# Gate stage: VectorE makes the normed input's low parts from PSUM and its full copies from high and low parts

### What is the reference?

```python
x = x + rmsnorm(mix, post_mix_norm[l])
h = rmsnorm(x, pre_ffn_norm[l])
f = (jax.nn.silu(h @ ffn_w_gate[l]) * (h @ ffn_w_up[l])) @ ffn_w_down[l]
x = x + rmsnorm(f, post_ffn_norm[l])
```

### What does the change do?

GpSimd's subtractions and TensorE's waits for them go. VectorE writes the low part straight from PSUM with its helper `low`, in place of the full copy, and makes the full copy later as high + low, in three new items `full`. The second half's row norms and residuals stand behind the first half's norm, and the second spill of x1 (`load` 7) behind the second half's squares. The evictions of the first two up units come earlier in the list.

```diff
-    s += tk("wo", (1, 0, 1), (1, 1, 1), (1, 2, 1), (1, 3, 1)) + [("rows", (0, 1))]
+    s += tk("wo", (1, 0, 1), (1, 1, 1), (1, 2, 1), (1, 3, 1))
     begin([("gate", 0), ("gate", 1)],
-          [("norm", (1, 0)), ("load", 6), ("load", 7), ("nsq", (1, 1))],
-          [("norm", (1, 1)), ("csum", 1), ("comb", 1)])
-    s += [("csum", 0), ("comb", 0), ("csum", 2), ("comb", 2), ("csum", 4), ("csum", 3), ("unit", by["up", 0]), ("unit", by["up", 1]), ("comb", 3), ("comb", 4)]
+          [("norm", (1, 0)), ("load", 6), ("rows", (0, 1)), ("resid", (0, 1)), ("nsq", (1, 1)), ("load", 7)],
+          [("norm", (1, 1)), ("full", 0), ("csum", 1), ("comb", 1)])
+    s += [("full", 1), ("csum", 0), ("comb", 0), ("full", 2), ("csum", 2), ("comb", 2), ("unit", by["up", 0]), ("csum", 4), ("unit", by["up", 1]), ("csum", 3), ("comb", 3), ("comb", 4)]
...
-                elif kind == "norm" and j[0] == 1:
-                    t = slice(512 * j[1], 512 * j[1] + 512)
-                    for k in range(KD):
-                        side_consumed(pool, (it, k))
-                        step(gp.tensor_tensor(hT[1][:, k, t], hfull[:, k, t], hT[0][:, k, t], ALU.subtract), "low_ready")
...
-                        if kd == ("gate", 0):
-                            pe.wait_ge(N["low_ready"], 8 * hf + k + 1)
...
+                elif kind == "full":
+                    t = slice(512 * (j > 0), 512 * (j > 0) + 512)
+                    for k in (range(8), range(4, 8), range(4))[j]:
+                        step(v.tensor_tensor(hfull[:, k, t], hT[0][:, k, t], hT[1][:, k, t], ALU.add))
...
-                        if stage == 1:
-                            hi_count[0] += 1
-                            dve.wait_ge(N["hi_ready"], hi_count[0])
-                            step.frees(v.tensor_scalar(hfull[:, k, t], b[:], cols[:, g0:g0 + 1], None, ALU.mult), (it, k))
-                        else:
-                            low(hT[1][:, k, t], b[:], hT[0][:, k, t], (it, k), cols[:, g0:g0 + 1])
-                        if stage == 1 and hf == 0 and k % 2:
-                            residual(stage - 1, 4 + k // 2)
+                        low(hT[1][:, k, t], b[:], hT[0][:, k, t], (it, k), cols[:, g0:g0 + 1])
```

More of the change, by code:

```diff
@@ L727, in build_program @@
             "ln_sq", "c2_w", "c2_s", "c2_hi", "c2_lo", "idr_ready", "quad_ready",
-            "low_ready", "acc_gained", "comb_sum", "comb_add", "comb_hi", "comb_lo", "w_sum", "w_quarter_hi", "t_copied", "sg_ready", "f_made", "tok_used", "ob_sq", "ob_gained")}
+            "acc_gained", "comb_sum", "comb_add", "comb_hi", "comb_lo", "w_sum", "w_quarter_hi", "t_copied", "sg_ready", "f_made", "tok_used", "ob_sq", "ob_gained")}
         z_out = [sem(f"z_out{i}") for i in range(2)]
@@ L890, in comb_of @@
             return (x, y, op) + ((b21, mul_operand(5, k)) if q == 3 else (b12, mul_operand(6, k)))
-        def comb_source(eng, q, k):
-            side_consumed(eng, (("norm", (1, int(q != 1))), k + 4 * (q != 4)))
         def comb_low(eng, q, k):
@@ L2522, in _ @@
                         last_gain(j[1] - 1)
+                elif kind == "full":
+                    t = slice(512 * (j > 0), 512 * (j > 0) + 512)
+                    for k in (range(8), range(4, 8), range(4))[j]:
+                        step(v.tensor_tensor(hfull[:, k, t], hT[0][:, k, t], hT[1][:, k, t], ALU.add))
                 elif kind == "csum" and j in (0, 1, 3):
                     for k in range(4):
-                        comb_source(dve, j, k)
                         x, y, op, dst, _ = comb_of(j, k)
```

### What did one profiled run look like?

How to read it: one execution, slowest core, us unless ns; L and a number is a source line. 1 busy time by engine, 2 the same in 40 slices (tenths; PEclk the granted TensorE clock), 3 DMA queues, 4 the chain that set the end, 5 groups by cost and what they waited for, 6 DMA issues and landing times. The chain is left out here.

```text
span 2194.4 us, 30026 instructions
## 1 busy us (share of the span) xinstructions
PE 2090.3 (95%) x10677; PEld 1758.4 (80%) x10685; DVE 1292.7 (59%) x1872; ACT 952.3 (43%) x1691; POOL 991.6 (45%) x723
## 2 busy tenths in 40 slices
PE   7999999889998999999999988989999999999997
PEld 7888878778786788888888867768888888887886
DVE  4443604867347734434379797789997865225532
ACT  4333215556224434343455654248884445444011
POOL 2333433534246688888840302210002468885344
PEclk9999999989999999999999999999999999999999
DMA  5233412453612112222254434210001111333331
GB/s 164 77 102 105 149 49 49 73 121 54 158 58 91 30 54 68 77 68 77 68 163 145 144 98 129 92 30 1 1 1 35 39 28 50 116 96 106 106 125 77
DMA packets 185892, 179.49 MB, mean 82 GB/s; under 512 B 27556, under 2 KB 147088, under 8 KB 184336
## 3 DMA queue, kind: packets, MB, share of 16 engines
q1 hardware_dynamic: 157568, 107.51, 16.9%
q10 hardware_dynamic: 19216, 46.99, 5.8%
q0 software_dynamic: 8960, 23.07, 4.8%
HBM read 150.81 MB, written 49.81 MB: 91 GB/s over the span
## 5 line engine op out<-in xcount | busy, mean ns | idle before, releaser
L1222 POOL TENSOR_SCALAR w_hi<-w_raw 128x1024 fp32r<-128x1024 f32 x67 | 76.3, 1139 | 465.1 <-issue 309.2
L1364 PE MATMUL gemm<-h_hi,w_hi 128*128 128x512 f32 x688 | 272.9, 397 | 4.5 <-POOL h_lo L1276 4.5
L1366 PE MATMUL gemm<-h_hi,w_lo 128*128 128x512 f32 x688 | 269.2, 391 | 0.0
L1365 PE MATMUL gemm<-h_lo,w_hi 128*128 128x512 f32 x688 | 269.0, 391 | 0.0
L968 POOL TENSOR_TENSOR w_lo<-wsum,w_hi 128x512 fp32r<-128x512 f32 x160 | 214.2, 1339 | 100.8 <-ACT w_hi L1841 92.8
L1841 ACT ACTIVATE w_hi<-wsum 128x512 fp32r<-128x512 f32 x171 | 108.2, 633 | 181.9 <-POOL wsum L959 93.6
L968 POOL TENSOR_TENSOR w_lo<-w_raw,w_hi 128x512 fp32r<-128x512 f32 x86 | 118.0, 1372 | 137.8 <-ACT w_hi L1841 133.4
L1225 POOL TENSOR_TENSOR w_lo<-w_raw,w_hi 128x1024 fp32r<-128x1024 f32 x67 | 166.2, 2481 | 5.6
L1446 PE MATMUL gemm<-h_hi,w_hi 128*128 128x512 f32 x416 | 162.0, 389 | 0.0
L1447 PE MATMUL gemm<-h_lo,w_hi 128*128 128x512 f32 x416 | 161.9, 389 | 0.0
L1448 PE MATMUL gemm<-h_hi,w_lo 128*128 128x512 f32 x416 | 161.9, 389 | 0.0
(11 more groups left out here) (494 smaller groups left out, 5414.5 us busy)
## 6 DMA issues: line engine op xcount, KB each, us to landing
w_raw<-in_w_in SPq DMA_DIRECT2D x60, 512.0 KB, 4.0
down_sums<-in_ffn_w_down POOLq DMA_DIRECT2D x24, 768.0 KB, 7.3
w_raw<-in_ffn_w_gate SPq DMA_DIRECT2D x22, 512.0 KB, 4.1
w_raw<-in_ffn_w_up SPq DMA_DIRECT2D x22, 512.0 KB, 4.1
w_raw<-down_sums SPq DMA_DIRECT2D x44, 256.0 KB, 2.7
w_raw<-in_ffn_w_down SPq DMA_DIRECT2D x44, 256.0 KB, 3.0
w_raw<-in_w_out SPq DMA_DIRECT2D x16, 512.0 KB, 3.8
sig_spill<-quad ACTq DMA_DIRECT2D x5, 1024.0 KB, 3.9
```

Source lines behind the costliest of these rows:

```text
L1222: gp.tensor_scalar(hi[:], raw[key % 4][:], 1.0, 0.0, ALU.mult, ALU.add).then_inc(pool_hi, 1)
L1364: mm(o, hi[:, k, m], act[0][:, k, t], start=k == 0, stop=False)
L1365: mm(o, hi[:, k, m], act[1][:, k, t], start=False, stop=False)
L1366: last = mm(o, lo[:, k, m], act[0][:, k, t], start=False, stop=k == kt - 1)
```

### What were the times without the change?

| | |
|---|---|
| median of 3 runs | 2194.05 us (2193.5 to 2198.15) |
| the profiled execution | 2196.55 us, span 2194.4 us |
| TensorE busy | 2090.3 us, 95% |
| VectorE busy | 1292.7 us, 59% |
| ScalarE busy | 952.3 us, 43% |
| GpSimd busy | 991.6 us, 45% |
| granted TensorE clock, mean | 0.978 |

### Faster or slower?

The edit hardly moved the run time (+0.23%).

The changed kernel takes 2199.48 us, the median of ten runs (2196.62 to 2201.89), against 2193.78 for the kernel before on the same footing. The ratio is 1.0023, with a 95% interval of 1.0016 to 1.0031: slower by about 5 us (3.5 to 6.8).

A forecast was written before the change was run, and what follows sets the result against it. VectorE's chain was taken to feed TensorE around the gate stage: +11.5 - 2.7 - 3 - 3 = +2.8 us, less 0.7 slack and 0 to 4 for low parts, so about no change: 2194.5 us, between 2187 and 2201.

The forecast's parts named there:

- TensorE gains room at the gate units but hands it back waiting: Gate units: TensorE no longer waits for GpSimd's sixteen subtractions (about 21 us), but waits later instead; about no change overall.
- The fifth multiplication after the first merged one needs the bank that VectorE's first product eviction frees: First merged gate pair: that multiplication depends on VectorE's product eviction, which started at 745.2 us before the change.
- faster residuals: Second half's residuals on VectorE: 1.97 us each beside GpSimd would fall towards 1.28, saving 2.7 us over four.
- squares that start sooner: Second half's norm: the squares no longer queue behind the second spill, saving about 3 us.
- faster first sums: VectorE's first sums, 1.5 us in the median against 0.69 alone, lose their GpSimd rival, saving about 3 us.
- slack at product 5's bank: Bank freed by VectorE's first product eviction: some 0.7 us of slack would absorb part of the longer chain.
- faster low parts: VectorE's last eight low parts, 12.58 us before, would meet GpSimd less often, saving 0 to 4 us.
- Additions: Sixteen additions moved to VectorE, at the uncontended 0.69 us plus issue, would add about 11.5 us to its chain.
- The norm's earlier end: VectorE would leave the norm near 689 us, not 694.5, through shorter residuals (2.7) and earlier squares (about 3).
- its clock may fall in the new gaps, worth a microsecond or two: TensorE's clock may drop in its new waiting gaps around the gate stage, costing a microsecond or two.
- The strongest way to the other side: GpSimd, held back by ScalarE's weight copies, leaves most low parts at 0.69; chain some 7 us shorter, 2186 us; faster: 0.27.

### Why was the prediction right, and what it sized wrongly?

The prediction was 2194.5 us, between 2187 and 2201, with about no change as the likeliest case (0.48) and 0.25 for slower by over 0.2%. Measured were 2199.48 us and a ratio of 1.0023 (1.0016 to 1.0031): inside the range, 5 us above the figure, and just beyond the 0.2% that it called no change.

**The main cause.** The change takes sixteen subtractions off GpSimd, which TensorE waited for only in the gate units, early in the stage, and puts sixteen additions on VectorE, whose sums, low parts and evictions set when the first merged products can run. In the trace these additions take 8.61 + 2.87 + 2.87 = 14.35 us of a chain that pauses once, for 0.56 us, between the end of the norm and the first product eviction. With them left out (the sums made of the high parts alone) the kernel took 2189.53 us, a ratio of 0.9977 to before (0.9967 to 0.9987); with the same additions made by GpSimd, 2194.47 us, a ratio of 0.9995 (0.9987 to 1.0004). At like mean granted clock (0.979 or 0.980) the changed kernel is still the slowest by 5 us or more: 2196.6 to 2199.3 us, against 2189.6 to 2191.5 without the additions and 2190.8 and 2191.0 with them on GpSimd. So the additions on VectorE are the loss, and without them the rest of the change gains about 5 us.

**"TensorE gains room at the gate units but hands it back waiting": right.** The second halves of the two gate units ended at 699.4 us, but TensorE then stood idle for 8.24 us until ScalarE evicted the first, and for 3.45 us before product 4 of the first merged pair. With ScalarE's evictions put earlier, the 8.24 us went and 9.1 us of waits stood before products 0, 1 and 4; the time was 2198.13 us, not clear of the changed kernel's 2199.48 by the noise. A wait of 8 us that is followed by a later wait on the same chain is not 8 us to be had.

**"The fifth multiplication after the first merged one needs the bank that VectorE's first product eviction frees": half right.** That is product 5. In the changed kernel the wait that came last was one product earlier, for the low part of product 4's weight, which waited for ScalarE, which waited for VectorE's last sums. When that weight was made earlier, product 4 started without a wait, and product 5 waited 6.47 us, until 0.1 us after VectorE's eviction; the kernel took 2202.45 us, no faster. Both waits hang on the same chain.

**The sum, term by term.** Over the stage, from an event that the change does not touch to the last eviction of the first pair, the trace lost 4.2 us (93.74 before, 97.96 after). The forecast was 11.5 for the additions, less 2.7 for faster residuals, 3 for squares that start sooner and 3 for faster first sums, so +2.8, less 0.7 of slack at product 5's bank, less 0 to 4 for faster low parts: +0.1 in the middle.

- Additions: 11.5 forecast, 14.35 measured. Two of the first eight ran beside GpSimd's split of the up weights, and those eight took 8.61 us in place of 5.8.
- The first sums, free of GpSimd's subtractions: 3 forecast. The first four gained 0.5 (6.1 to 5.6 us), for the same reason, and the next four 3.8 (6.6 to 2.8). The last eight low parts gained 3.9 (12.58 to 8.65). Not in the forecast were a gain of 1.9 in the first four low parts, a gain of 1.1 and a loss of 3.5 in the sums of the last two groups, and a wait of 0.56 for TensorE. Together with the additions this makes 7.1 us net from the end of the norm to the first product eviction. The forecast's terms for that stretch (11.5 - 3, less 0 to 4) gave 4.5 to 8.5. That the net falls inside is in part luck, as terms that were missed have both signs.
- The norm's earlier end: 5.7 forecast (2.7 from the residuals, about 3 from the squares), 3.5 measured. The residuals were right: 7.84 us for four beside GpSimd, 5.25 without. So were the squares, in the main: VectorE's wait for them fell from 5.25 us to 1.35 (neither part was tested alone). The diagonals for the second half's transposing products (rows of x times the diagonals) were ready 5.7 us earlier, as forecast: 684.91 - 658.64 = 26.27 before, 678.34 - 657.75 = 20.59 after. What failed is that TensorE's clock was left out of the sum: TensorE had been idle for 3.58 us before the second half's transposing products, the mean granted clock from 670 to 685 us was 0.77 of the full 2.4 GHz, so part of it at 1.2, and the 64 products took 10.02 us where they had taken 7.30 at the full clock.
- Slack at the bank: 0.7 forecast to the good, 0.6 measured to the bad, since product 4 started late and its first matmuls ran at the lower clock (0.80 and 0.63 us each in place of 0.39). From its first matmul to that of product 5 it is 4.32 us after and 2.72 before. By TensorE's rows, 1.6 of the stage's 4.2 us lie there, and the other 2.6 in product 4's later start (745.68 - 657.75 = 87.93 us from the mark against 743.95 - 658.64 = 85.31).

Against the middle of the forecast the stage is 4.1 us longer: 0.6 of it from the end of the norm to the first product eviction, 2.2 in the norm and 1.3 at the bank. The step that failed is thus "its clock may fall in the new gaps, worth a microsecond or two": it was said and then not added. The slower transposing products alone took 2.7 us more, and the slower start of product 4 1.6. Timelines, the diagonals, the transposing products and the first matmuls of products 4 and 5; first the kernel before, ScalarE and TensorE:

```profile
684.07 0.84 ACT L1780 ACTIVATE diag<-con,rs 128x128 f32<-128x128 f32 x2 [2.55 <-DVE rs L2265]
...
685.56 7.30 PE L1486 MATMUL side<-diag,x 128*128 128x128 f32 x64
...
743.95 0.39 PE L1446 MATMUL gemm<-h_hi,w_hi 128*128 128x512 f32 x1
...
746.67 0.39 PE L1446 MATMUL gemm<-h_hi,w_hi 128*128 128x512 f32 x1
```

The changed kernel, where product 4 starts at 745.68 after a wait of 3.45 us:

```profile
677.51 0.83 ACT L1769 ACTIVATE diag<-con,rs 128x128 f32<-128x128 f32 x2 [2.55 <-DVE rs L2254]
...
678.45 10.02 PE L1475 MATMUL side<-diag,x 128*128 128x128 f32 x64 [3.58 <-DVE diag L2556]
...
750.00 0.39 PE L1435 MATMUL gemm<-h_hi,w_hi 128*128 128x512 f32 x1
```

Views of the granted clock in windows of 15 us (columns: window, length, TensorE busy with its instructions, granted clock, DMA share, GB/s), first the changed kernel, then the kernel before, where the transposing products lie in the second window:

```profile
670.00:685.00 15.00, 11.43 (x57) 0.77 0.41 163
...
745.00:760.00 15.00, 14.32 (x57) 0.89 0.26 71
```

```profile
670.00:685.00 15.00, 12.70 (x40) 0.77 0.70 280
685.00:700.00 15.00, 13.15 (x89) 1.00 0.00 1
```

The kernel before had its low-clock stretch while TensorE worked on the first half's gate units, which ended only 0.7 us after the diagonals for the transposing products were ready (685.56 against 684.91), so little of it told; the changed kernel had one on the transposing products, which VectorE's chain waits for.

**The strongest way to the other side** was that GpSimd, held back by ScalarE's later copies, would leave VectorE's last low parts at 0.69 us and bring 2186 us. They did get shorter, 12.58 to 8.65 us, but the last four sums, at 6.36 us in place of 2.87, met GpSimd instead and gave 3.5 of those 3.9 us back. By its own sum that way was also worth less than stated: all eight at 0.69 us and issue save 6.8 us, and 2.8 - 0.7 - 6.8 is -4.7, so some 2189 us and not 2186.

**The order of the up units** was at most a small gain: with their evictions put back behind the last sums, the kernel took 2202.30 us, a ratio of 1.0030 (1.0018 to 1.0041) that does not stand clear of the changed kernel's, and the stage 2.9 us longer, as TensorE then waited 5.71 us for the first up unit's bank. VectorE's first product eviction came 2.0 us earlier there, so that eviction alone does not set the end of the stage.

### What carries over to other kernels?

Before work is moved from one engine to another, look at which engine's chain ends the stage, not at which engine TensorE waits for at the start of it: here 4.5 us of TensorE's visible waits for GpSimd's low parts were removed at the price of 14.35 us on the engine that had almost no slack. A wait that TensorE shows can be tested by removing it alone; if others of nearly the same length appear behind it, look for the chain that they hang on. And a new gap on TensorE should be priced by what runs right behind it, since here the lower clock fell on that.

### What did the runs show of the hardware?

VectorE additions with both inputs in SBUF are held up by GpSimd's instructions, and how much depends on which instruction they meet. Timeline of the changed kernel, GpSimd and VectorE:

```profile
701.22 2.65 POOL L1221 TENSOR_TENSOR w_lo<-w_raw,w_hi 128x1024 fp32r<-128x1024 f32 x1
701.71 2.72 DVE L2519 TENSOR_TENSOR ca<-hfull 128x512 f32<-128x512 f32 x1
```

The addition, 0.69 us alone, ends 0.56 us after GpSimd's instruction (701.71 + 2.72 = 704.43 against 701.22 + 2.65 = 703.87), as if it had waited for it and then run. The Trainium skill, page "SBUF — State Buffer", section "Who interferes with whom", says that a VectorE instruction with two SBUF inputs and a GpSimd instruction that reads SBUF exclude each other, and that the one that starts second is blocked until the first is done; these two rows agree. So does the product eviction of the changed kernel at 747.89, with one input in PSUM: it took 0.69 us in the middle of a GpSimd instruction that ran from 747.39 for 1.62. That even an instruction of four columns pays for it, 1.14 us in place of 0.16 with the additions on GpSimd, was not expected, and one of them was a TENSOR_SCALAR with a single SBUF input (at 668.54 in that run, 1.14 us): two inputs are not the only case. It made the row norms of the second half twice as long (667.40 to 673.65, 6.25 us, there, and 665.68 to 668.47, 2.79, in the changed kernel). Pauses of GpSimd that another engine causes are therefore worth time to VectorE: where GpSimd's weight work ran on without them, in the run with product 4's weight copied earlier, the last eight low parts took 11.55 us, and 6.73 where GpSimd met them least, with the gate units evicted earlier.
